# ScalarE builds the second one-hot, VectorE makes the tile remainders of the u pass, and GpSimd is left with the gathers

**Trace summary.** One profiled execution on the slowest core, in us unless ns is written; L12 is line 12 of the kernel. 1 busy time (PEld: TensorE's weight loads), 2 busy tenths in 40 slices (PEclk: granted clock), 3 DMA queues, 4 the chain that ended last, 5 costly groups with the idle time before them and its releaser, 6 DMA issues.

```text
span 2858.4 us, 35898 instructions
## 1 busy us (share of the span) xinstructions
PE 2500.3 (87%) x10956; PEld 1971.5 (69%) x10956; DVE 2190.8 (77%) x3858; ACT 1069.9 (37%) x2316; POOL 909.4 (32%) x537
## 2 busy tenths in 40 slices
PE   5978889999899789988888878888758999999996
PEld 4767766565466568776677767676646888888885
DVE  4867623665687738788888888888768888888888
ACT  2332133444212332444444444446523333333333
POOL 2014004421123224444444444444332222322221
PEclk9989989999999899999899999999979999999998
DMA  6546642111133244677677777777899999999995
GB/s 267 218 176 249 255 161 85 63 59 61 63 127 127 89 166 156 213 265 263 243 280 269 272 258 251 264 254 275 295 372 383 387 382 381 393 374 390 388 371 218
DMA packets 223808, 697.58 MB, mean 244 GB/s; under 512 B 15840, under 2 KB 111456, under 8 KB 181472
## 3 DMA queue, kind: packets, MB, share of 16 engines
q1 hardware_dynamic: 165984, 367.25, 36.2%
q0 software_dynamic: 37632, 270.55, 24.8%
q10 hardware_dynamic: 20096, 58.72, 5.4%
HBM read 614.67 MB, written 81.79 MB: 244 GB/s over the span
## 4 chain that ended last, share of the span: by engine, by line
PE 47%; DVE 24%; ACT 8%; DVEq 8%; DMA 6%; issue 4%; ACTq 2%; POOL 1%; SPq 0%; PEldq 0%; PEld 0%; POOLq 0%
PE ps L857 27%; PE ps L548 7%; DVE g_acc L1761 5%; PE ps L533 4%; DVE hot L1712 3%; DVE arena L1429 3%; ACT hot2g L1255 3%; DVEq L1395 2%; DMA rows<-in_rows,pick_e 2%; PE ps L560 2%; ACTq L1287 2%; DVEq L1408 2%; ACT staged L1264 2%; DMA arena<-in_weights 2%; DMA ring<-in_weights 1%
## 5 line engine op out<-in xcount | busy, mean ns | idle before, releaser
L1973 POOL DMA_INDIRECT rows<-in_rows,pick_e x256 | 343.3, 1341 | 626.6 <-DVE g_acc L1761 592.6
L1968 POOL TENSOR_TENSOR t_lo<-raw,t_hi 128x1024 fp32r<-128x1024 f32 x129 | 326.9, 2534 | 501.7 <-ACT t_hi L1236 501.5
L1236 ACT CAST t_hi<-raw 128x1024 fp32r<-128x1024 f32 x256 | 267.9, 1046 | 494.0 <-PE ps L857 487.4
L857 PE MATMUL ps<-t_hi,c_hi 128*128 128x512 f32 x1024 | 403.7, 394 | 42.7 <-DVE c_lo L1727 23.8
L857 PE MATMUL ps<-n_hi,t_hi 128*128 128x512 f32 x1024 | 424.2, 414 | 17.7 <-POOL t_lo L1968 17.7
L857 PE MATMUL ps<-n_lo,t_hi 128*128 128x512 f32 x1024 | 412.1, 402 | 0.0
L857 PE MATMUL ps<-n_hi,t_lo 128*128 128x512 f32 x1024 | 410.7, 401 | 0.0
L1903 POOL TENSOR_TENSOR w_lo<-ring,w_hi 128x1024 fp32r<-128x1024 f32 x76 | 190.8, 2516 | 666.8 <-ACT w_hi L989 559.8
L857 PE MATMUL ps<-t_lo,c_hi 128*128 128x512 f32 x1024 | 401.7, 392 | 0.0
L857 PE MATMUL ps<-t_hi,c_lo 128*128 128x512 f32 x1024 | 401.7, 392 | 0.0
L1761 DVE SCALAR_TENSOR_TENSOR g_acc<-rows,small,g_acc 128x1024 f32<-128x1024 f32 x254 | 328.2, 1292 | 92.8 <-ACT small L1288 72.3
(11 more groups left out here) (195 smaller groups left out, 4341.0 us busy)
## 6 DMA issues: line engine op xcount, KB each, us to landing
raw<-in_table SPq DMA_DIRECT2D x256, 512.0 KB, 7.0
ring<-in_weights SPq DMA_DIRECT2D x44, 2048.0 KB, 7.9
act_scratch<-act_out SPq DMA_DIRECT2D x128, 256.0 KB, 2.6
gate_scratch<-staged ACTq DMA_DIRECT2D x16, 2048.0 KB, 9.3
gate_in<-gate_scratch SPq DMA_DIRECT2D x32, 1024.0 KB, 15.2
act_in<-act_scratch SPq DMA_DIRECT2D x128, 256.0 KB, 10.3
arena<-in_weights ACTq DMA_DIRECT2D x24, 1024.0 KB, 9.3
arena<-in_weights SPq DMA_DIRECT2D x2, 2048.0 KB, 20.8
```

The lines of the kernel that those rows point to most:

```text
L857: last = mm(out, a, b_, start=start and x == 0, stop=stop and x == len(pairs) - 1, skip_group_check=True)
L1236: copy(t_hi[:, t % 2, :], raw[:, t % 4, :]).then_inc(hi_ready, 1)
L1968: G.tensor_tensor(t_lo[:, t % 2, :], raw[:, t % 4, :], t_hi[:, t % 2, :].bitcast(F32), ALU.subtract).then_inc(lo_ready, 1)
L1973: G.indirect_dma_start(rows[:, j % 4, :], None, rows_in, bass.IndirectOffsetOnAxis(ap=pick_e[:, j:j + 1], axis=0)).then_inc(row_in[j % 4], 16)
```

**Old kernel.**

| what | value |
|---|---|
| median of three executions | 2853.12 us |
| the profiled execution's own time | 2860.28 us |
| its span | 2858.4 us, granted TensorE clock 0.945 |
| PE, PEld busy | 2500.3, 1971.5 us (87%, 69%) |
| DVE busy | 2190.8 us (77%) |
| ACT, POOL busy | 1069.9, 909.4 us (37%, 32%) |
| POOL `t_lo`, 129 times | 326.9 us, mean 2534 ns |
| ACT `t_hi`, 256 times | 267.9 us, mean 1046 ns |
| ACT `hot2g`, 512 times | 163.8 us, mean 391 ns (they overlap) |
| first and last start of POOL `t_lo` | 1051.3 and 2083.4 us |
| first and last start of the v pass's matmuls on `t_lo` | 2108.4 and 2833.8 us |
| last top-16 candidate sum | 1902.1 us |

**Reference program.**

```python
def chunk(xc):                       # 128 tokens
    q = (xc @ w_q).reshape(128, 8, 2, 64)
    s = jnp.einsum('thpd,hpnd->thpn', q, keys)
    top_s, top_i = lax.top_k(s, 16)
    cand = top_s[:, :, 0, :, None] + top_s[:, :, 1, None, :]
    best_s, best_j = lax.top_k(cand.reshape(128, 8, 256), 16)
    i1 = jnp.take_along_axis(top_i[:, :, 0], best_j // 16, axis=-1)
    i2 = jnp.take_along_axis(top_i[:, :, 1], best_j % 16, axis=-1)
    expert, g = i1 * 128 + i2, jax.nn.softmax(best_s, axis=-1)
    u = jnp.take(u_tab, expert, axis=0)
    act = gelu(jnp.einsum('thkd,td->thk', u, xc), approximate=False) * g
    v = jnp.take(v_tab, expert, axis=0)
    return jnp.einsum('thk,thkd->td', act, v)
```

**Modification.** Of each gate step below 96, ScalarE makes `hot2g` by itself: the absolute difference of the iota and the key index (four `Abs` with a negated index as bias), a drain, then `Relu(gate - gate * difference)` (four), from negated columns `sel_n` that it now writes with `sel_t`; from step 96 on `hot2` is still compared on VectorE. `lower_tile` moves from GpSimd to VectorE, behind the hot keys of its tile. The slots of the gathers begin at tile 16 instead of 20, none lies on tiles 124 to 127, and two each on tiles 132 to 143; ScalarE's slot coefficients come ahead of the gelu. The first four raw tiles are loaded before the barrier (the tile `raw` lies elsewhere in memory for it), four `act_in` tiles at tile 64, and the loads for the final step later.

```diff
@@ memory
-        raw = sb("raw", [P, 4, D])
...
+        raw = sb("raw", [P, 4, D])
...
-        sel_t = sb("sel_t", [P, 3, 2 * P])
+        sel_t, sel_n = sb("sel_t", [P, 3, 2 * P]), sb("sel_n", [P, 2, 2 * P])
@@ -297,12 +297,17 @@
 
         def slots_of(k):
 
-            if k < 4 * SEARCH_BODIES:
+            if k < 16 or P - 4 <= k < P:
                 return ()
             if k < 4 * CROWDED:
-                return (k - 4 * SEARCH_BODIES,)
-            j = 96 + 2 * (k - 4 * CROWDED)
-            return (j, j + 1) if k < P + 8 else (k,)
+                return (k - 16,)
+            if k < P - 4:
+                j = 100 + 2 * (k - 4 * CROWDED)
+                return (j, j + 1)
+            if k < P + 4:
+                return (k - 12,)
+            j = 120 + 2 * (k - P - 4)
+            return (j, j + 1) if k < P + 16 else (k,)
 
         def steps_of(k):
 
@@ -334,6 +339,12 @@
             sp.dma_start(par[:], params).then_inc(consts_in, 16)
             sp.dma_start(cst[:], consts).then_inc(consts_in, 16)
             sp.dma_start(c_row, c_rows).then_inc(c_in, 16)
+
+            def load_tile(K):
+
+                after(sp, lo_ready, K - 3)
+                n = K // P
+                sp.dma_start(raw[:, K % 4, :], table[K % P, :, n * D:(n + 1) * D]).then_inc(raw_in[K % 4], 16)
 
             def load_unit(u, half):
                 sp.dma_start(ring[:, half * UNIT:(half + 1) * UNIT], u).then_inc(unit_in[half], 16)
@@ -415,15 +426,14 @@
                 sp.wait_ge(gt2_stored, 16 * (g + 1))
                 if g == 0:
                     sp.wait_ge(xg_stored, 32)
+                else:
+                    sp.wait_ge(scaled, 4 * KC)
+                    sp.wait_ge(x1_copied, tbase[g] + S // P)
+                    for k in range(4):
+                        load_tile(k)
 
 
             all_done(sp)
-
-            def load_tile(K):
-
-                after(sp, lo_ready, K - 3)
-                n = K // P
-                sp.dma_start(raw[:, K % 4, :], table[K % P, :, n * D:(n + 1) * D]).then_inc(raw_in[K % 4], 16)
 
             def store_act(k):
 
@@ -444,8 +454,6 @@
                 sp.dma_start(act_in[:, t, :], act_dram[bass.ds(4 * i + t, 1)].rearrange("a p n -> (a p) n")
                              ).then_inc(act_loaded[t], 16)
 
-            for k in range(4):
-                load_tile(k)
             for x in range(2):
                 load_scores(sp, False, x)
             for x in range(2):
@@ -463,17 +471,12 @@
                     for half in range(2):
                         sp.wait_ge(gates_stored[half], 16 * QUARTERS // 2)
                     load_gates(0, 0)
-                    load_act(0, 0)
+                if k == P // 2:
+                    for t in range(4):
+                        load_act(0, t)
                 if k:
                     store_act(k - 1)
             store_act(P - 1)
-            load_gates(1, 1)
-            for t in range(1, 4):
-                load_act(0, t)
-            sp.dma_start(f_gf, g_final).then_inc(fin_in, 16)
-            for x in range(2):
-                sp.dma_start(f_gt2[x], gt2_dram[x]).then_inc(fin_in, 16)
-                sp.dma_start(f_x1a[:, x, :], x1_dram[x]).then_inc(fin_in, 16)
 
             def step(i, t, half, last=False):
 
@@ -487,11 +490,15 @@
             for i in range(4):
                 for t in range(4):
                     step(i, t, i % 2)
+                    if i == 0 and t == 0:
+                        load_gates(1, 1)
                 load_gates(i + 2, i % 2)
                 if i == 0:
-                    for j in range(4):
-                        sp.dma_start(f_x1b[:, j, :], x1_dram[2 + j]).then_inc(x1b_in, 16)
-                if i == 2:
+                    sp.dma_start(f_gf, g_final).then_inc(fin_in, 16)
+                    for x in range(2):
+                        sp.dma_start(f_gt2[x], gt2_dram[x]).then_inc(fin_in, 16)
+                        sp.dma_start(f_x1a[:, x, :], x1_dram[x]).then_inc(fin_in, 16)
+                if i == 3:
                     sp.wait_ge(y_final, 1)
                     sp.dma_start(outs[0][0, 0:P, :], g_acc[:, 0, :]).then_inc(y_stored, 16)
             with sp.Fori(2, 15) as ii:
@@ -502,6 +509,8 @@
                     load_gates(i + 2, half)
             for t in range(4):
                 step(30, t, 0)
+            for j in range(4):
+                sp.dma_start(f_x1b[:, j, :], x1_dram[2 + j]).then_inc(x1b_in, 16)
             sp.wait_ge(y_final, 2)
             sp.dma_start(outs[0][0, P:2 * P, :], g_acc[:, 1, :]).then_inc(y_stored, 16)
             for j in range(4):
@@ -1248,11 +1257,22 @@
 
             def scale_hot(s):
 
-                act.wait_ge(hot2_ready, s + 1)
+                col = P * ((s // 32) % 2) + 4 * (s % 32)
+                if s >= 96:
+                    act.wait_ge(hot2_ready, s - 95)
+                    act.wait_ge(g_done, s - 1)
+                    for x in range(4):
+                        last = A(hot2g[:, s % 2, x, :], hot2[:, s % 2, x, :], ACT.Copy,
+                                 scale=sel_t[:, 2, col + x:col + x + 1])
+                    last.then_inc(hot2g_ready, 1)
+                    return
+                for x in range(4):
+                    A(hot2[:, s % 2, x, :], iota, ACT.Abs, bias=sel_n[:, 0, col + x:col + x + 1])
+                act.drain()
                 after(act, g_done, s - 1)
-                col = P * ((s // 32) % 2) + 4 * (s % 32)
                 for x in range(4):
-                    last = A(hot2g[:, s % 2, x, :], hot2[:, s % 2, x, :], ACT.Copy, scale=sel_t[:, 2, col + x:col + x + 1])
+                    last = A(hot2g[:, s % 2, x, :], hot2[:, s % 2, x, :], ACT.Relu,
+                             bias=sel_t[:, 2, col + x:col + x + 1], scale=sel_n[:, 1, col + x:col + x + 1])
                 last.then_inc(hot2g_ready, 1)
 
             def copy_gates(s):
@@ -1276,8 +1296,11 @@
 
                 act.wait_ge(sel_turned, stage)
                 half = (stage + 1) % 2
-                copy(sel_t[:, :, half * P:(half + 1) * P], ps[:, 2, 0:3 * P].rearrange("p (x n) -> p x n", x=3)
-                     ).then_inc(sel_copied, 1)
+                copy(sel_t[:, :, half * P:(half + 1) * P], ps[:, 2, 0:3 * P].rearrange("p (x n) -> p x n", x=3))
+                A(sel_n[:, :, half * P:(half + 1) * P], ps[:, 2, P:3 * P].rearrange("p (x n) -> p x n", x=2), ACT.Copy,
+                  scale=-1.0)
+                act.drain()
+                act.sem_inc(sel_copied, 1)
 
             def gathered(j, t):
 
@@ -1295,6 +1318,9 @@
                 if t == 0 and (k // 4 - SEARCH_BODIES) % 8 == 0 and stage:
                     take_block(stage)
                 split_tile(k // 4, t + 1)
+                for j in slots_of(k)[:1]:
+                    if j:
+                        gathered(j - 1, (j - 1) % 4)
                 if k:
                     gelu(k - 1)
                 for s in steps_of(k):
@@ -1303,9 +1329,8 @@
                         copy_gates(s - 1)
                 if k == P - 4:
                     copy_gates(STEPS - 1)
-                for j in slots_of(k):
-                    if j:
-                        gathered(j - 1, (j - 1) % 4)
+                for j in slots_of(k)[1:]:
+                    gathered(j - 1, (j - 1) % 4)
                 if t == 1 and (k // 4 + 1 - SEARCH_BODIES) % 8 == 0:
                     b = (k // 4 + 1 - SEARCH_BODIES) // 8 + 2
                     exp_block(b % 2, 1, b)
@@ -1331,9 +1356,9 @@
             for i in range(4):
                 for t in range(4):
                     turn(i, t, static=P + 4 * i + t)
-                    if (i, t) == (1, 2):
+                    if (i, t) == (2, 2):
                         square(0, g_acc[:, 0, :])
-                    if (i, t) == (2, 0):
+                    if (i, t) == (3, 0):
                         root(0)
             with act.Fori(4, 31) as i:
                 for t in range(4):
@@ -1708,9 +1733,10 @@
                 half = (s // 32) % 2
                 cols = slice(P * half + 4 * (s % 32), P * half + 4 * (s % 32) + 4)
                 dve.wait_ge(sel_copied, s // 32 + 1)
-                after(dve, hot2g_ready, s - 1)
-                tt(hot2[:, j], sel_t[:, 1, cols].unsqueeze(2).broadcast_to(four), iota.unsqueeze(1).broadcast_to(four),
-                   ALU.is_equal).then_inc(hot2_ready, 1)
+                if s >= 96:
+                    dve.wait_ge(hot2g_ready, s - 1)
+                    tt(hot2[:, j], sel_t[:, 1, cols].unsqueeze(2).broadcast_to(four),
+                       iota.unsqueeze(1).broadcast_to(four), ALU.is_equal).then_inc(hot2_ready, 1)
                 after(dve, g_done, s - 1)
                 tt(hot1[:, j], sel_t[:, 0, cols].unsqueeze(2).broadcast_to(four), iota.unsqueeze(1).broadcast_to(four),
                    ALU.is_equal).then_inc(hot1_ready, 1)
@@ -1773,6 +1799,11 @@
                     dve.drain()
                     row_add(j - 1, (j - 1) % 4, (j - 1) // P, opens=(j - 1) % P == 0)
 
```

(21 more changed lines are left out.)

**Effect.** Faster: a run takes 3.9% less time than it did.

The changed kernel takes 2740.51 us (median, 2738.61 to 2744.57) against 2853.39 us before: ratio 0.9606, 95% interval 0.9589 to 0.9622, so 112.9 us or 3.9% faster. The profiled spans are 2742.8 and 2858.4 us.

What follows compares the result with a forecast made beforehand. VectorE was taken to set the pace on tiles 20 to 115 of the u pass. Sum: 2853 - 105 - 16 - 12 - 7 + 8 + 5 = 2726 us, range 2680 to 2790.

Steps and rivals of the forecast that it cites:

- VectorE's time on tiles 20 to 115: u pass, tiles 20 to 115: VectorE sets the pace; about 1.1 us less on each of 96 tiles, -105 us.
- The stalls beside GpSimd: Tiles 20 to 115: GpSimd's subtractions seem to hold VectorE up, about 1 us per tile, which the change takes away.
- drains and waits: Tiles 20 to 115: drains and short waits bring VectorE's 6.6 us busy per tile to 6.9 to 7.1.
- The comparison on ScalarE: VectorE loses a 0.69 us comparison; ScalarE, 3.7 us per tile, gets four operations and a drain, 5.1, fitting under 7.
- The start: Start of the u pass: the early raw loads give -7 us.
- remainders queued behind long searches: Tiles 0 to 19 of the u pass: remainders wait behind long searches, +5 us.
- Tiles 116 to 127: Stretch before the seam: eight crowded tiles gain a remainder each, the last four lose two slots each, together -12 us.
- Seam and v pass: Seam: TensorE's wait for the coefficients falls from 23.8 to about 8 us, -16 us; v pass: +8 us.
- four more tiles with two slots: v pass: four more double-slot tiles cost +8 us.

**Why the prediction came out right, and which of its terms did not.**

**Main cause: VectorE's time on tiles 20 to 115.** The kernel got 112.9 us faster, and in the profiles these 96 tiles went from 774.5 to 663.0 us, -111.5 us; the other stages cancel to -4 us. VectorE sets the pace there. Its work fell by one comparison, which ScalarE took: -58 us. It rose by the remainder: +109 us. (Both are counted from start to start, as VectorE overlaps neighbouring operations by 0.08 us; their lengths are 0.69 and 1.22 us.) It lost the time in which it stood still beside GpSimd's subtraction, about -120 us by the lengths of its instructions, and one more slot's add lies in the later window, +2 us. That makes -67 us of busy time; measured is 669.4 to 604.0, -65.4. The rest is idle time, 105.1 to 59.0 us, -46: the 56.6 us in which its add waited for ScalarE's coefficient went, and 9 us of short gaps stand in that place. That VectorE sets the pace was tested: with the comparison put back alone its busy time grew by 57.6 us and these tiles by 54.3. TensorE's mean granted clock rose too, from 0.94 to 1.00, and its busy time fell by 35.6 us; no run held the clock, but with the comparison back TensorE's busy time grew by only 11.4 of the 54.3 us, so the clock is taken as a companion of the shorter waits and not as a term of its own. The forecast had 2726 us, 2680 to 2790; it was 2740.5.

**The stalls beside GpSimd.** The forecast took them for about 1 us per tile, from a candidate sum that ran 2.6 instead of 0.4 us until GpSimd's subtraction ended. They were there: VectorE's busy time with the move of the remainder alone, made in the old kernel, went from 669.4 to 659.8 us although 109 us of work were added, so about 119 us of stalls went, 1.2 us per tile. With the remainder put back on GpSimd in the changed kernel they came back as some 135 us, 1.4 per tile, on other instructions: the add ran 1.79 us in the mean instead of 1.285, up to 3.30. So it is the overlap that costs, for several kinds of operation that fall into it. The reduction (0.686 us in both) and the top-8 searches were never longer. The Trainium skill, "SBUF — State Buffer", section "Who interferes with whom", says that VectorE and GpSimd share a pair of ports which one of them holds for a whole instruction, that an operation of two SBUF inputs contends with GpSimd's reads, as copy and cast in a two-port mode do, and that a reduction on trn2 does not; the lengths here (two-input adds, copy and cast long, reduction unchanged) agree.

**What the move is worth.** It depends on what else is there. Alone in the old kernel it brought 53 us (2852.8 to 2799.5 us). On tiles 20 to 115 it was worth 60 us, 50 of idle time and only 10 of busy time: a wait for the coefficient of 56.6 us fell to 1.8, since VectorE now has its own work while ScalarE finishes. In the changed kernel the move brings 14 us (2754.9 to 2740.5), 28 us on tiles 20 to 115 less what tiles 0 to 19 lose: with the remainder put back on GpSimd that wait was only 0.7 us, so the other edits had removed it already. Whether the comparison's move to ScalarE did that or the earlier coefficients, no run shows. The forecast named the stalls and the comparison, and let 0.3 to 0.5 us per tile stand for drains and waits; it never said that this means a wait of 0.6 us goes. Measured idle was 1.09 us per tile before and 0.61 after, and busy 6.29 instead of the 6.6 forecast (the stalls were 1.2 and not 1.0, and the tiles before were 6.97 us busy and not 7.05): two misses that cancelled, so that its 6.9 to 7.1 us per tile held (6.91) partly by luck. So did the total: its misses by stage, +16 on tiles 0 to 19, +12 at seam and v pass together, +4 at the start, -15 on tiles 116 to 127 and -6 on tiles 20 to 115, cancel to about 11 us in the profiles.

**The comparison on ScalarE.** Put back on VectorE alone it cost 55 us (2795.5 us). ScalarE was forecast to need 5.1 us per tile and to fit; it is busy 518.8 us over 96 tiles, 5.4 each, and TensorE waited for it only 1.8 us there. That part held.

**The order of the coefficients** was no term of the forecast, and none in the result: with it undone alone the kernel takes 2737.6 us.

**The start: -7 forecast, -2.8 measured.** TensorE's first matmul of the u pass came at 1051.0 in place of 1053.8 us. No run undid the early raw loads alone. In the old kernel with only the remainder moved, it came at 1051.8 us with the old loads, and in the runs with the early loads between 1047.6 and 1051.3 us, so what the early loads bring is not shown.

**Tiles 0 to 19: +5 forecast, +21.2 measured.** This was the largest miss. The step "remainders queued behind long searches" was right in kind and a quarter of its size. VectorE works in order, and the searches of these tiles stand two parts to a tile; TensorE's two tile buffers do not bridge the longer of them. In the timeline of the changed kernel two remainders there start at 1062.96 and 1070.08 us, 7.1 us apart with nothing but search between, where TensorE's tile takes 5.5. With the remainder back on GpSimd the stage took 113.3 us, and with the move alone in the old kernel 131.4: the move is the main cause. The slots that now begin at tile 16 add to it: tiles 16 to 19 took 31.7 us in the changed kernel, 25.6 with the old plan of slots put back alone and 23.5 with the remainder back on GpSimd. So 6 us of the miss is what four early slots cost once the remainder is on VectorE too, and the forecast had no term for them.

**Tiles 116 to 127: -12 forecast, -26.9 measured.** The move alone shortens them from 144.1 to 125.7 us, though VectorE gets a remainder more per tile; the forecast had that as a cost and counted no stall there. Sparing the last four tiles their slots gave the rest (117.2, and 128.5 with the old slots put back), but that time is only moved: the seam and the first 24 tiles of the v pass took 184 us in the changed kernel and 174 with the old slots.

**Seam and v pass: -8 forecast together, +4.5 measured.** The seam shrank as forecast, by 19 us, but the v pass grew by 23.5 where +8 stood for four more tiles with two slots. The forecast added two terms that are one: with the old loads put back alone the seam grew by 5.7 us and the v pass shrank by 7.5, and the kernel took 2743.3 us. In the seam the queues move 319 to 387 GB/s, as in the v pass, and in the kernels with slots there VectorE works them off, so a wait of TensorE there is work done ahead. The late part of the v pass has one pace in both kernels: 2398 matmuls in 545.0 us before and 2490 in 568.5 after, 5.45 and 5.48 us per tile. Nearly all the loss, 21 us, lies in its first 181 us: 676 matmuls before, 584 after. Putting the old slots back alone brought nearly the old pace again (667 matmuls) and 7 us of time (2733.7 us), so the new plan of slots is a loss; by the traces 6 us of it lie in tiles 16 to 19 above. Whether VectorE or the queues bound the first tiles of the v pass stays open, as a slot loads both and no run changed one without the other. The trace leans to the queues. Its twelve tiles with two slots, in the changed kernel:

```profile
2005.90:2111.30 105.40, 77.30 (x273) 59.85 (x274) 85.54 (x109) 31.97 (x72) 25.35 (x22) 0.83 0.99 373
```

They take 8.8 us each with VectorE busy 7.1 and the DMA share at 0.99. An estimate for VectorE is 4.84 us of a one-slot tile (484.3 us in 100 tiles) plus 2.4 of a slot, 7.2 us; for the queues it is 2.06 MB of a one-slot tile (376 GB/s in 5.48 us) plus 1.06 MB of a slot, 3.1 MB, 8.4 us at 373 GB/s.

**What to carry to other kernels.**

An operation on GpSimd is not off the path because GpSimd is idle two thirds of the time: look at the durations of VectorE's instructions that overlap it, above all those whose maximum is several times their minimum, and count the excess into the pace. Price a move between engines by stage and by what the receiving engine does in order just ahead of it, and count waits apart from work: the same move was worth 53 us in one kernel and 14 in the other. Where a pass is bound by queues or by a backlog, a wait at its start can be prepayment: here 5.7 us less at the seam came with 7.5 us more in the v pass.

**What the hardware showed that was not expected.**

- The time lost beside GpSimd's subtraction moves with the timing. In the kernel before it fell on a 16-element copy (2.16 us in the mean, 0.17 without) and on the candidate sum; with the subtraction still on GpSimd and the rest of the change made it fell on the 1024-element add (1.79 us in the mean, 1.28 without). A median of the add's durations (1.285 us) shows none of it; the mean and the maximum (3.30 us) do.
- ScalarE's `Relu` with both bias and scale from memory takes 480 ns where `Abs` with a bias takes 390 and `Copy` with a scale 391; four in a row take 1.65, 1.27 and 1.28 us.
